# Expert_u's two column halves: a ScalarE copy and a 224-column VectorE add in place of one 448-column VectorE reduction

### What is the reference?

```python
def peer_ffn(h, w_query, sub_keys_1, sub_keys_2, expert_u, expert_v):
    ...
        u = expert_u[idx]
        act = jax.nn.gelu(jnp.einsum('td,thkd->thk', xc, u).astype(jnp.float32), approximate=False)
        w = (g * act).astype(h.dtype)
        return jnp.einsum('thk,thkd->td', w, expert_v[idx])
```

### What does the change do?

ScalarE copies the second half of the bank to `col_lo` in SBUF; VectorE then adds the first half, from PSUM, and `col_lo`. VectorE's wait for TensorE becomes a wait for ScalarE's copy. ScalarE's copy stands behind its cast of that turn. The tokens' high and low parts are kept at a stride of 224 columns in place of 256, and `col_lo` lies in the space that this leaves. GpSimd's gather of expert rows, which overwrites that space, waits for the last sum.

```diff
+        hTe = at("hTe", HT, [P, 2, KD, DENSE], F32R)
+        col_lo = at("col_lo", HT + 8 * KD * DENSE, [P, 2, DENSE])
...
-                    mm(both, wh[:, k, :], hT[:, :, k, 0:DENSE], start=k == 0, stop=k == KD - 1,
+                    mm(both, wh[:, k, :], hTe[:, :, k, :], start=k == 0, stop=k == KD - 1,
                        skip_group_check=True)
...
-                    m = mm(both[:, 0, :], wl[:, k, :], hT_hi[:, k, 0:DENSE], start=False,
+                    m = mm(both[:, 0, :], wl[:, k, :], hTe[:, 0, k, :], start=False,
                            stop=k == KD - 1, skip_group_check=True)
...
-                        f(hT_hi[:, k, :], block_of(T_EXPERTS, k), ACT.Copy).then_inc(
+                        f(hTe[:, 0, k, :], block_of(T_EXPERTS, k)[:, 0:DENSE], ACT.Copy).then_inc(
                             sem("hT_hi"), 1)
...
+            def lo_half(q, r):
+
+                used(act, U0 + q, r)
+                f(col_lo[:, q % 2, :], col[q % 2][:, DENSE:2 * DENSE], ACT.Copy).then_inc(
+                    sem("u_half"), 1)
+
             def u_chunk(q, r):
                 split(U0 + q + AHEAD, r)
+                lo_half(q, r)
                 act.wait_ge(sem("u_sum"), r * 4 + q + 1)
                 f(act_e[:, r * 4 + q, :], sum_ps[q % 2], ACT.Gelu).then_inc(sem("gelu"), 1)
...
                 split(U0 + HALF + s + AHEAD)
+                lo_half((HALF + s) % 4, (HALF + s) // 4)
             keep_gates(STEPS - 1)
             gelu_gated(STEPS - 2)
...
             split(U0 + HALF + STEPS - 1 + AHEAD)
+            lo_half((NKEYS - 1) % 4, (NKEYS - 1) // 4)
             gelu_gated(STEPS - 1)
...
                 used(pool, U0 + NKEYS - 1)
+                pool.wait_ge(sem("u_sum"), NKEYS)
...
-                v.tensor_tensor(hT_lo[:, k, :], block_of(T_EXPERTS, k),
-                                hT_hi[:, k, :].bitcast(F32), ALU.subtract).then_inc(sem("hT"), 1)
+                v.tensor_tensor(hTe[:, 1, k, :], block_of(T_EXPERTS, k)[:, 0:DENSE],
+                                hTe[:, 0, k, :].bitcast(F32), ALU.subtract).then_inc(sem("hT"), 1)
...
             def both_halves():
 
                 n = summed[0]
-                used(dve, U0 + n)
+                dve.wait_ge(sem("u_half"), n + 1)
                 if n >= 2:
 
                     dve.wait_ge(sem("gelu"), n - 1)
-                v.tensor_reduce(sum_ps[n % 2],
-                                col[n % 2][:, 0:2 * DENSE].rearrange("p (a s) -> p s a", a=2),
-                                AX_X, ALU.add).then_inc(sem("u_sum"), 1)
+                v.tensor_tensor(sum_ps[n % 2], col[n % 2][:, 0:DENSE], col_lo[:, n % 2, :],
+                                ALU.add).then_inc(sem("u_sum"), 1)
```

### What does the profiler show before the change?

How to read it: one execution, slowest core, us unless ns; L and a number is a source line. 1 busy time by engine, 2 the same in 40 slices (tenths; PEclk the granted TensorE clock), 3 DMA queues, 4 the chain that set the end, 5 groups by cost and what they waited for, 6 DMA issues and landing times.

```text
span 1651.8 us, 30034 instructions
## 1 busy us (share of the span) xinstructions
PE 1612.2 (98%) x9740; PEld 1434.1 (87%) x9740; DVE 1021.3 (62%) x2174; ACT 895.6 (54%) x1633; POOL 1110.2 (67%) x604
## 2 busy tenths in 40 slices
PE   8989999999999999999999999999999999999998
PEld 7867899999999999999999797978888786788887
DVE  6274478997788877888888578552223467432223
ACT  5565555555555554555555568245555656455454
POOL 4815778999877754332224576458888895588886
PEclk9999999999999999999999999999999999999999
DMA  6633545666655568998988452135555563255553
GB/s 223 182 103 124 184 167 191 209 210 203 213 181 172 176 228 327 321 333 308 313 319 303 147 179 92 39 109 190 191 190 178 166 203 105 101 189 193 187 195 118
DMA packets 92531, 320.72 MB, mean 194 GB/s; under 512 B 10528, under 2 KB 10528, under 8 KB 92192
## 3 DMA queue, kind: packets, MB, share of 16 engines
q1 hardware_dynamic: 82272, 284.00, 51.7%
q0 software_dynamic: 9216, 33.56, 5.3%
q10 hardware_dynamic: 960, 2.13, 0.4%
HBM read 318.04 MB, written 1.05 MB: 193 GB/s over the span
## 4 chain that ended last, share of the span: by engine, by line
PE 86%; DVE 5%; ACT 3%; DMA 2%; issue 2%; POOL 2%; ACTq 0%; SPq 0%; DVEq 0%; POOLq 0%
PE col L977 12%; PE acc L679 7%; PE acc L680 7%; PE acc L681 7%; PE col L1332 7%; PE col L981 7%; PE acc L1019 5%; PE col L1336 4%; PE acc L1023 3%; PE col L1019 3%; PE mb L1019 3%; DMA w_raw<-in_expert_v 2%; PE col L1023 1%; PE col L716 1%; PE mb L1023 1%
## 5 line engine op out<-in xcount | busy, mean ns | idle before, releaser
L2153 POOL TENSOR_TENSOR w_lo<-w_raw,w_hi 128x1024 fp32r<-128x1024 f32 (+2 forms) x394 | 932.3, 2382 | 270.6 <-ACT w_hi L1548 242.4
L1548 ACT ACTIVATE w_hi<-w_raw 128x1024 fp32r<-128x1024 f32 (+1 forms) x539 | 565.6, 1052 | 274.7 <-DMA w_raw<-in_expert_v 98.1
L977 PE MATMUL col<-hT,w_hi 128*128 128x448 f32 x1024 | 232.9, 369 | 0.0
L977 PEld LDWEIGHTS col<-hT,w_hi 128*128 128x128 f32 x1024 | 183.1, 189 | 12.3
L2947 DVE TENSOR_TENSOR w_lo<-w_raw,w_hi 128x1024 fp32r<-128x1024 f32 x128 | 156.4, 1223 | 0.2 <-ACT w_hi L1548 0.2
L3236 DVE TENSOR_REDUCE mb<-col 128x256 f32<-128x512 f32 x64 | 44.8, 700 | 180.4 <-PE col L1336 180.4
L981 PEld LDWEIGHTS col<-hT,w_lo 128*128 128x128 f32 x1024 | 133.8, 191 | 4.0
L981 PE MATMUL col<-hT,w_lo 128*128 128x224 f32 x1024 | 133.9, 273 | 0.0
L1332 PE MATMUL col<-hT,w_hi 128*128 128x512 f32 x512 | 128.9, 392 | 1.8 <-DVE hT L2451 1.8
L1019 PE MATMUL acc<-W,w_hi 128*128 128x448 f32 x512 | 127.1, 369 | 1.3 <-DVE W L2898 0.9
L2325 POOL DMA_INDIRECT expert_rows<-in_expert_v,sparse_in x32 | 46.2, 1444 | 118.2 <-DVE W L2898 62.8
(11 more groups left out here) (622 smaller groups left out, 3432.6 us busy)
## 6 DMA issues: line engine op xcount, KB each, us to landing
w_raw<-in_expert_u SPq DMA_DIRECT2D x128, 512.0 KB, 3.2
w_raw<-in_expert_v SPq DMA_DIRECT2D x128, 512.0 KB, 6.5
w_raw<-in_w_mlp SPq DMA_DIRECT2D x128, 512.0 KB, 3.2
w_raw<-in_w_in SPq DMA_DIRECT2D x24, 512.0 KB, 3.7
w_raw<-in_w_qkv_o SPq DMA_DIRECT2D x24, 512.0 KB, 3.9
w_raw<-in_w_query SPq DMA_DIRECT2D x16, 512.0 KB, 3.3
w_raw<-in_w_gate SPq DMA_DIRECT2D x16, 512.0 KB, 3.2
w_raw<-in_w_qkv_e SPq DMA_DIRECT2D x12, 512.0 KB, 4.2
```

Of the source, the lines that this page charges most:

```text
L977: mm(both, wh[:, k, :], hT[:, :, k, 0:DENSE], start=k == 0, stop=k == KD - 1, skip_group_check=True)
L1548: f(w_hi[:, s, 0:w], w_raw[:, s, 0:w], ACT.Copy).then_inc(sem(f"hi{s}"), 1)
L2153: g.tensor_tensor(w_lo[:, s, 0:w], w_raw[:, s, 0:w], w_hi[:, s, 0:w].bitcast(F32), ALU.subtract).then_inc(sem(f"lo{s}"), 1)
```

### What were the times without the change?

| what | value |
|---|---|
| time of the profiled execution | 1653.51 us |
| its span | 1651.8 us |
| busy in the span: TensorE matmul / VectorE / ScalarE / GpSimd | 98% / 62% / 54% / 67% |
| L977, matmuls of 448 columns | x1024, 232.9 us, mean 369 ns |
| L981, matmuls of 224 columns | x1024, 133.9 us, mean 273 ns |
| L2708, VectorE's reduction over the halves | x128, 80.9 us, mean 632 ns |
| L1548, ScalarE's weight casts (whole kernel) | x539, mean 1052 ns |
| granted TensorE clock of the span | 0.996 of full speed |

### Faster or slower?

The kernel needs nearly the same time, 0.41% more.

The changed kernel takes 1658.67 us (median of 6 runs, 1657.94 to 1663.21) against 1652.32 us (median of 6, 1651.41 to 1656.24): 6.35 us more. The ratio is 1.0041, 95% interval 1.0025 to 1.0056: slower, by 0.4%. The profiled execution took 1657.94 us, its span is 1656.2 us, 4.4 us longer than that of before.

What follows compares the result with a forecast made beforehand. TensorE was taken to set expert_u's pace, with only added latency able to reach it. 1653.1 us plus 2.2 for second-gate stalls and 0.7 at the last chunk summed to 1656.0; predicted 1655.9, range 1652.9 to 1659.2.

Steps and rivals of the forecast that it cites:

- VectorE's shorter pass buys next to nothing by itself: expert_u stage: VectorE's sum has a whole chunk of slack before TensorE needs the bank again, so shortening it buys nothing.
- The chain to VectorE's next instruction grows by 0.15 us: Sum path in expert_u: copy, signal and add take about 0.69 us to VectorE's next instruction, before 0.54.
- The way to no slowdown: Copy starts early, relieved VectorE finishes its one-hots no later than before; time stays at 1653.2 us.
- The stalls of the second gates grow by 2.2 us: Last 56 chunks: later one-hots start stalls about ten pairs earlier; sum over 28 pairs rises from about 0.8 to 3 us.
- 0.7 us at the last chunk, for the cast ahead of the copy: Last chunk: copy stands behind a ScalarE cast; gelu, gating and first expert_v matmuls move by roughly 0.7 us.
- Nothing is added in the top-16 part by a late sum, as such a sum finds its copy ready: Top-16 part: VectorE may lag, but a late sum with its copy ready costs only 0.3 us; nothing added.
- A stride of 224 for the tokens changes neither column counts nor weight loads: Tokens' layout in expert_u: the 224 stride leaves TensorE's column counts and weight loads unchanged; no time was added for it.

### Why the prediction fell short of the loss, and what of it held

The measured outcome: 6.35 us slower (ratio 1.0041), because the path from TensorE's last matmul of a chunk to everything that needs its sum now runs through ScalarE, which works through its program in order, and, for a smaller part, because of the tokens' new stride. With the stride kept and ScalarE's copy taken out, the kernel took 1653.41 us in place of 1658.67. By the starts of the matmuls 6.7 us are lost up to the first matmuls of expert_v: 4.9 us by the copy in the chain and 1.8 us by the stride.

The forecast was 1655.9 us, 2.8 us over the 1653.1 us then known, with a chance of 0.53 for no difference beyond 0.2% and of 0.40 for slower; slower came, with more than twice the loss. That the time lies in the range of 1652.9 to 1659.2 us is luck in part. The range ended 6.1 us over 1653.1, less than the measured loss; the kernel before came out 0.8 us lower with more executions.

- **VectorE's shorter pass buys next to nothing by itself: held.** Its pass fell from 80.9 to 51.1 us of busy time. With a 224-column add right behind TensorE and no ScalarE in between (the second half left out of the sum), the kernel took 1651.00 us against 1652.12 (ratio 0.9992, 0.9983 to 1.0002), and a chunk of the top-16 part kept its 2.524 us. The page "VectorE: DVE Perf Modes" of the Trainium skill, section "Why PSUM operands drop a tier", says that an instruction with a PSUM operand in fp32 gets the 1× rate and no faster one. The trace is in line with it: VectorE's products over 312 and 492 columns, with one operand in PSUM, took 0.48 and 0.67 us, about 1 ns for each further column.
- **The chain to VectorE's next instruction grows by 0.15 us: held.** It went from 0.54 to 0.70 us. The way to no slowdown, a copy that starts early and one-hots that come no later, did not happen: the copy itself waited 1.52 us for TensorE to end the chunk, and the one-hots ended 2.98 us after its start, where they had ended 2.81 us after the start of the reduction.
- **The stalls of the second gates grow by 2.2 us: held, with both sums too high.** TensorE makes two steps of gates ahead of every two chunks, and the second waits for VectorE's last one-hots. These stalls cost 1.8 us more between chunks 97 and 127. The forecast had them begin ten pairs of chunks earlier and grow from 0.8 to 3 us in all; they began eight pairs earlier and grew from 0.5 to 2.2 us. With VectorE's merging product moved behind the one-hots, that stretch fell from 92.6 to 90.4 us and the kernel to 1656.10 us. The chain is copy, sum, gelu, the product that applies the gates, the merging product (gelu of the newest chunk times its gates), last two one-hots. Moving the first two one-hots ahead of the sum made the kernel slower, 1661.38 us, because they had been filling the time of the gelu.
- **0.7 us at the last chunk, for the cast ahead of the copy: held.** It was 0.8 us. With the cast moved behind the gelu, the last of the eight weight loads that open expert_v came 1.40 us after the first in place of 2.26.
- **Nothing is added in the top-16 part by a late sum, as such a sum finds its copy ready: held up to chunk 66, and failed there.** Chunks 0 to 66 took the same 169.42 us with the stride alone and in the changed kernel. At chunks 66 and 67 0.3 us were lost: ScalarE's table loads, its exponentials and its casts stood ahead of two copies; VectorE waited 3.44 us for the first, and TensorE 0.20 us for the sum after the second.
- **"A stride of 224 for the tokens changes neither column counts nor weight loads": true as written, but the conclusion, no cost, failed.** With the stride alone a chunk takes 2.540 us in place of 2.524, and the stage up to expert_v is 1.8 us longer. The whole time, 1653.41 against 1652.12 us (ratio 1.0007, 0.9997 to 1.0017), is within noise by itself; the pace is not, as all six traces with the new stride have 2.540 us and both with the old one 2.524. Which address matters, the 896-byte step between the eight blocks or the 7168-byte one between high and low parts, was not tried.
- **The step that was missing: what else stands in ScalarE's program around the new wait.** The forecast followed the sum forward, to VectorE and TensorE, and counted of ScalarE's own list the last cast alone. Two bursts of DMA issues, of four and five, cost 2.0 us (0.7 and 1.3). Before, the burst of five began while TensorE was still on a chunk. Behind a copy that waits for TensorE it came after that chunk, on the chain: VectorE waited 2.73 us for a gelu that had cost it 0.89, and one chunk's period grew from 3.40 to 4.72 us. With the bursts ahead of the copy the kernel took 1656.74 us, and 1.4 us came back; the other 0.6 stayed, as the copy then waited 2.66 us behind the first burst. The Trainium skill, "PSUM — Partial Sum Buffer", section "Engine vs sequencer instructions", has the rule: "ScalarE/VectorE/GpSimdE queues are strict FIFO." The trace agrees: ScalarE's next activation started 3.00 us after the copy's end, behind the issues.

The forecast's terms of 2.2 and 0.7 us measured 1.8 and 0.8. Of the loss up to expert_v, 1.8 us by the stride and 2.3 us between chunks 66 and 81 (2.0 by the bursts, 0.3 by the work ahead of the copy at chunks 66 and 67) had no term. In the two profiled executions the kernel before lost 2.4 us in expert_v that the changed one did not. That is scatter: with the shorter add in the kernel before, this stretch took 316.35 us, and in the changed kernel 316.36.

### What carries over to other kernels?

A wait put into an in-order engine moves everything behind it, and everything ahead of it delays what waits for it: before adding one, read that engine's whole list around it, for casts, table loads, DMA issues and work for other stages. Where an engine waits for its input, as VectorE did here, splitting its pass over two engines only lengthens the chain; whether a split pays where the engine is bound by its busy time, no run here shows. A change of layout "on the side" is to be timed alone.

### What did the runs show of the hardware?

- TensorE's pace changed with the layout of its moving operand: with blocks 896 bytes apart in place of 1024, and the low part 7168 bytes behind the high part in place of 8192, sixteen matmuls (eight of 448 and eight of 224 columns) took 2.540 us in place of 2.524, with the same column counts and weight loads and a granted clock of 1.00 from 300 to 400 us in both.
- DMA issues on ScalarE's queue took 0.5 to 0.7 us each: with five of them in between, its next activation started 3.0 us after the one before had ended.
- ScalarE's copy of 224 float32 columns out of PSUM took 0.33 to 0.36 us, and where VectorE was free its add started 0.39 us after the start of a copy of 0.36 us.
- A table load of ScalarE took 1.28 us.
